# Second layer's preparation, first tile: the order of the receptance mix and the wait of ScalarE's first sigmoids

## The diff under test

VectorE mixes the receptance's blocks 4 and 6 first and signals each on a semaphore of its own. ScalarE waits for these two signals, runs the sigmoids of chunks 0 and 1 of the first tile, and waits for the whole receptance mix after that. In the first tile the sigmoids of chunk 1 so stand ahead of the evacuation of the key's chunk 0; the other tiles keep their order.

```diff
--- before.py
+++ after.py
@@ -1562,6 +1562,7 @@
         loaded = [st.sem(f"weights_loaded{s}") for s in range(2)]
         chunk_done, evacuated = st.sem("chunk_done"), st.sem("evacuated")
         u_ready, xx_ready, first_ready, mixed = (st.sem(n) for n in ("u_ready", "xx_ready", "first_ready", "mixed"))
+        rows_free = st.sem("sigmoid_rows_free")
         last_copied, shift_stored = st.sem("last_copied"), st.sem("shift_stored")
         v_stored = [st.sem(f"v_stored{s}") for s in range(2)]
         keep_in = st.sem("keep_loaded")
@@ -1802,8 +1803,10 @@
                     evacuate(("g", 0), n, lora[:, 1, chunk(n)], ACT.Sigmoid)
                 for n in range(NCH):
                     evacuate(("g", 1), n, lora_g2[:, chunk(n)], ACT.Sigmoid)
+                act.wait_ge(rows_free, 2)
+                sigmoids(0, 0)
+                sigmoids(0, 1)
                 act.wait_ge(mixed, MIXED["r"])
-                sigmoids(0, 0)
                 for j in range(KD):
                     b = j % 2
                     if j >= 2:
@@ -1812,7 +1815,7 @@
                     for n in range(NCH):
                         evacuate(("k", j), n, Kt[:, b, chunk(n)])
                         square(j, n)
-                        if n < 2:
+                        if n == 1 or (n == 0 and j):
                             sigmoids(j, n + 1)
                     decays(j)
                     norm_log(j, 0)
@@ -1853,6 +1856,15 @@
                     for k in range(KD):
                         op = dve.scalar_tensor_tensor(X[:, to, k, cols], XX[:, k, cols], mu[:, SIX.index(name), k:k + 1],
                                                       U[:, k, cols], ALU.mult, ALU.add)
+                    op.then_inc(mixed, 1)
+
+                def mix_receptance():
+                    first = (4, 6)
+                    for k in (*first, *(k for k in range(KD) if k not in first)):
+                        op = dve.scalar_tensor_tensor(X[:, 1, k], XX[:, k], mu[:, SIX.index("r"), k:k + 1], U[:, k],
+                                                      ALU.mult, ALU.add)
+                        if k in first:
+                            op.then_inc(rows_free, 1)
                     op.then_inc(mixed, 1)
 
                 def with_receptance(i):
@@ -1927,7 +1939,7 @@
                 dve.wait_ge(chunk_done, order.end(("a", 0)))
                 mix("k", 0)
                 dve.wait_ge(chunk_done, order.end(("g", 1)))
-                mix("r", 1)
+                mix_receptance()
                 dve.wait_ge(q["omka"], 1)
                 dve.wait_ge(keep_in, 16)
                 for i in range(KD):
```

## What the kernel has to compute

```python
prev = jnp.concatenate([shift_prev[:, None, :].astype(u.dtype), u[:, :-1]], axis=1)
xx = prev - u
xm = u[:, :, None, :] + xx[:, :, None, :] * p['rwkv_mu'][i]
xr, xw, xk, xv, xa, xg = [xm[:, :, j] for j in range(6)]
r = xr @ p['rwkv_wr'][i]
k = xk @ p['rwkv_wk'][i]
v = xv @ p['rwkv_wv'][i]
w = -jax.nn.softplus(-(p['rwkv_w0'][i] + jnp.tanh(xw @ p['rwkv_w1'][i]) @ p['rwkv_w2'][i])) - 0.5
...
a = jax.nn.sigmoid(p['rwkv_a0'][i] + (xa @ p['rwkv_a1'][i]) @ p['rwkv_a2'][i])
g = jax.nn.sigmoid(xg @ p['rwkv_g1'][i]) @ p['rwkv_g2'][i]
```

## Where the time went without the edit

| what | value |
|---|---|
| time, median of 3 runs | 3451.14 us (3449.41 to 3456.92) |
| the profiled execution: its time | 3448.62 us |
| the profiled execution: its span | 3446.9 us |
| mean granted clock of TensorE over the span | 0.964 |
| TensorE matmul busy | 3233.1 us, 94% of the span |
| VectorE busy | 1235.3 us, 36% |
| ScalarE busy | 904.9 us, 26% |
| ScalarE's idle time at line 1758 that the receptance mix (line 1854) ended | 9.5 us, once |

### Profiler output for the unedited kernel

The page is one execution under the profiler, slowest core; times in us unless marked ns, Lnnn a source line. Parts: engine busy times, 40 slices in busy tenths (PEclk is TensorE's granted clock), DMA queues, the critical chain, the costliest instruction groups (busy, mean ns, idle before and its releaser), DMA issues. The chain is left out here.

```text
span 3446.9 us, 66014 instructions
## 1 busy us (share of the span) xinstructions
PE 3233.1 (94%) x29038; PEld 2824.9 (82%) x29038; DVE 1235.3 (36%) x2117; ACT 904.9 (26%) x1667; POOL 562.8 (16%) x443
## 2 busy tenths in 40 slices
PE   8997888899999999899999799999898999999997
PEld 6995447799999999664666699997355999999996
DVE  5885544512121211614454444443333211111114
ACT  4122436411111111201545122221322211111112
POOL 1342112022221222000010111111000222122121
PEclk9998999999999999899999899998798999999998
DMA  2234542011111111031242422231200111111112
GB/s 104 63 80 128 166 135 76 26 53 46 47 46 40 53 38 46 28 94 39 96 145 102 101 50 50 50 58 52 109 0 25 44 43 49 43 47 52 37 50 69
DMA packets 176271, 222.42 MB, mean 65 GB/s; under 512 B 104915, under 2 KB 126164, under 8 KB 175476
## 3 DMA queue, kind: packets, MB, share of 16 engines
q1 hardware_dynamic: 163556, 174.42, 17.5%
q0 software_dynamic: 12432, 43.80, 3.5%
HBM read 180.63 MB, written 37.55 MB: 63 GB/s over the span
## 5 line engine op out<-in xcount | busy, mean ns | idle before, releaser
L2892 PE MATMUL f_out<-f_u_hi,f_weights_hi 128*128 128x352 f32 x2112 | 686.9, 325 | 26.3 <-POOL f_weights_lo L2867 25.4
L2893 PE MATMUL f_out<-f_u_lo,f_weights_hi 128*128 128x352 f32 x2112 | 679.9, 322 | 0.0
L2894 PE MATMUL f_out<-f_u_hi,f_weights_lo 128*128 128x352 f32 x2112 | 679.2, 322 | 0.0
L2867 POOL TENSOR_TENSOR f_weights_lo<-f_weights,f_weights_hi 128x1024 fp32r<-128x1024 f32 (+2 forms) x168 | 323.5, 1926 | 1558.6 <-ACT f_weights_hi L2914 1558.6
L1678 PE MATMUL rf_out<-rf_mixed,rf_weights 128*128 128x352 f32 (+2 forms) x1344 | 411.4, 464 | 17.4 <-DVE rf_mixed L1854 17.4
L2892 PEld LDWEIGHTS f_out<-f_u_hi,f_weights_hi 128*128 128x128 f32 x2112 | 398.2, 189 | 32.2 <-POOL f_weights_lo L2867 27.1
L2893 PEld LDWEIGHTS f_out<-f_u_lo,f_weights_hi 128*128 128x128 f32 x2112 | 399.3, 189 | 0.0
L2894 PEld LDWEIGHTS f_out<-f_u_hi,f_weights_lo 128*128 128x128 f32 x2112 | 398.2, 189 | 0.0
L1678 PEld LDWEIGHTS rf_out<-rf_mixed,rf_weights 128*128 128x128 f32 (+2 forms) x1344 | 245.4, 185 | 178.4 <-issue 48.1
L2975 DVE TENSOR_TENSOR f_product<-f_out,f_gate 128x352 f32<-128x352 f32 x132 | 69.2, 525 | 860.3 <-PE f_out L2894 857.7
L2892 PE MATMUL f_out<-f_inner_hi,f_weights_hi 128*128 128x352 f32 x1056 | 342.2, 324 | 4.0 <-DVE f_inner_lo L2986 4.0
(11 more groups left out here) (393 smaller groups left out, 4885.4 us busy)
## 6 DMA issues: line engine op xcount, KB each, us to landing
f_weights<-in_w_gu SPq DMA_DIRECT2D x88, 512.0 KB, 3.6
f_weights<-in_w_down SPq DMA_DIRECT2D x48, 256.0 KB, 2.6
rf_weights<-in_w_rkv SPq DMA_DIRECT2D x24, 512.0 KB, 4.5
f_weights<-in_w_down SPq DMA_DIRECT2D x32, 320.0 KB, 2.9
all_hT<-in_cache_k SPq DMA_DIRECT2D x32, 256.0 KB, 4.8
all_hT<-in_cache_k POOLq DMA_DIRECT2D x32, 256.0 KB, 4.3
all_hT<-in_cache_v SPq DMA_DIRECT2D x32, 256.0 KB, 4.1
all_hT<-in_cache_v POOLq DMA_DIRECT2D x32, 256.0 KB, 4.1
```

Of the source, the lines that this page charges most:

```text
L2867: pool.tensor_tensor(lo[:, s, :w], raw[:, s, :w], hi[:, s, :w].bitcast(F32), ALU.subtract).then_inc(lo_ready, 1)
L2892: pe.matmul(out, hi[:, s, w], x_hi, start=(k == 0), stop=False)
L2893: pe.matmul(out, hi[:, s, w], x_lo, start=False, stop=False)
L2894: last = pe.matmul(out, lo[:, s, w], x_hi, start=False, stop=(k == parts - 1))
```

## Expected

TensorE was taken to set the time where the change acts; 5.42 us of pause plus 2.81 us of slow clock make 8.2 us, so 3451.1 - 8.2 = 3443 us, range 3438.5 to 3448.

## On the chip

Change in run time: -0.24%.

The kernel with the change takes 3442.27 us (median of 10 runs, 3437.35 to 3450.65); the kernel before 3451.93 us (10 runs, 3446.62 to 3457.95). The ratio is 0.9976, 95% interval 0.9966 to 0.9986. That is 0.0024 x 3452 = 8.3 us less, with 4.8 to 11.7 us as the interval.

The account below looks back on a forecast made before the run.

Parts of the forecast that it names:

- The pause: First tile, TensorE idle between the first key chunk and the second chunk's small products: 5.42 us, said to go.
- The clock: Behind the pause, granted 0.51 over 6 us: small products 0.68 and next key chunk 2.13 us longer, 2.81 us to go.
- No new wait further on: Third chunk's small products near 1628.4 find banks freed by second sigmoids ending near 1624.6; receptance product needs full mix near 1635.
- Nothing gives it back: Whole 8.2 us lie on TensorE's path and nothing visible returns them: 3451.1 to 3443 us.
- The rival: Long busy stretch: clock dips later instead; six dips of 2.8 us give 3460 us, one moved dip 3446; slower 0.03.
- The chances: Whole kernel: faster by over 0.2% 0.60, within 0.2% 0.37, slower 0.03.
- the bound of 0.2%: Whole kernel's time: 6.9 us, the limit between faster and within; the forecast saving lies just beyond it.
- the two first cases: Whole kernel: faster by over 0.2%, at 0.60, and within 0.2%, at 0.37.

## Review

### Why the prediction was right

It said 3443 us (3438.5 to 3448), 8.2 us less than before; measured were 3442.27 us and, by the ratio, 8.3 us less (4.8 to 11.7). A second series of the same kernel gave 3442.3 us, 10.0 us less (6.6 to 13.5).

- **The main cause.** TensorE stood idle for 5.42 us in the first tile, because ScalarE held the first sigmoids back until all eight receptance blocks were mixed, and those sigmoids empty the two banks that the next small, low-rank products need. The first tile's sigmoids overwrite the normed input of only two blocks, 4 and 6, so they need only those two mixes. With the early wait the pause is gone, and the clock's fall behind it: from the first key product to the second tile's second set of small products it took 46.37 us before and 38.07 us after, 8.30 us less. The two terms below make 8.23 of it; the other 0.07 us is that, without a pause, the small products start 4.93 us after the key chunk of 5.00 us began. With the new order of the mix but the old wait, the pause was 5.42 us again and the kernel took 3451.27 us, ratio 0.9999. With ScalarE waiting for six of eight mixes the pause was 2.95 us and the ratio 0.9987.
- **The pause, said to be 5.42 us.** Right: the small products follow the key chunk without a wait. The first sigmoids were put at 2.5 us after the mix begins and came at 2.58.
- **The clock, said to give back 2.81 us.** Right: the granted clock behind the pause was 0.51 over 6 us before, and it was 1.00 in the same place after; four small products 0.86 us instead of 1.54, the second key chunk 5.00 instead of 7.13. By the Trainium skill, "TensorE: Matmul & The Clock Gate", Part 1, the section "What's actually happening", TensorE's clock has two states, 1.2 and 2.4 GHz; the traces agree, with 0.50 and 1.00 in the stretches that lie wholly at one level. This term varies: behind the same pause, with the new order alone, it was 2.49 us, as TensorE then worked for a shorter time at the low level: its mean granted clock up to the next small products was 0.69 over 8.21 us, against 0.66 over 8.53 us before.
- **No new wait further on.** Right: the third chunk's small products, which need the sigmoids of chunk 1, found their banks free, and the receptance product started 8.2 us after the whole mix had ended. With only the sigmoids of chunk 0 early and those of chunk 1 behind the whole mix, this is where a pause of 0.67 us appeared; the kernel then took 3445.09 us, ratio 0.9979. The prediction did not say how much each of the two moves brings: it is 7.56 us for chunk 0's sigmoids and 0.74 us for chunk 1's.
- **Nothing gives it back.** Right, although a single pair of profiles seems to say otherwise: the changed kernel's profiled span was 3446.4 us against 3446.9. It had lost 2.9 us ahead of the change and 4.7 us between the projections and the output projection. The 2.9 us are scatter between executions, as the code there is unchanged, and so is over half of the 4.7 us, since the same kernel, executed again, had 2.7 us of it less: over six profiled executions the layer's first projection started between 1442.8 and 1448.0 us, and the part behind took 576.4 to 582.8 us, longest in a kernel with the old wait, and 581.1 and 578.4 us in two executions of the changed kernel. A loss of 2 us or so there isn't excluded by these traces, but the two series of times, 8.3 and 10.0 us less where the stretch gives 8.3, show none. The rival, a later fall of the clock in the long busy stretch, did not come: it was 1.00 over 229 us.
- **The chances.** The saving was put just beyond the bound of 0.2%; measured it is 0.24%, and its interval of 0.14 to 0.34% holds the bound. Putting the two first cases close was what the size deserved.

### What to carry to other kernels

When one buffer is used again, wait for the readers of the rows that are overwritten and let those readers run first; a wait for the whole group was here a pause of 5.42 us on the engine that sets the time, though the engine that waited had plenty of idle time. Price a pause of TensorE with what its clock costs behind it: here 2.81 and 2.49 us on 5.42, and 1.69 us on 2.95. And judge a saving of 8 us in 3450 by the stretch that it acts on, which repeated within 0.4 us, and by many runs; the two profiled spans with the full pause, 3446.9 and 3456.4 us, differ by 9.5 us.

### What the hardware showed beyond what was expected

The clock fell also behind the pause of 2.95 us, with ScalarE waiting for six mixes, and there it fell only after TensorE had taken up work again: in the pause itself it was granted at 1.00, the four small products still took 0.86 us, and the key chunk behind them ran at 0.50, the 1.2 GHz level, between 1627 and 1630 us. In the kernel before, it fell inside the pause of 5.42 us, so the small products were slow already (1.54 us):

```profile
1627.00:1628.00 1.00, 0.00 (x0) 0.01 (x1) 0.00 (x0) 1.00 (x3) 0.00 (x0) 0.50 0.00 0
```

A pause of 0.67 us left the clock at 1.00. The Trainium skill, "TensorE: Matmul & The Clock Gate", the section "Why this matters for your kernels", advises against idle gaps of TensorE between bursts of matmuls, because they bring the lower level back; these traces agree for 2.95 and 5.42 us, with 1.69 and 2.81 us of loss.

Two equal pauses of 5.42 us lost 2.81 us (the kernel before) and 2.49 us (new order of the mix, old wait). The windows from the small products behind the pause to the next small products show where the difference lies; in order, the kernel before, the new order with the old wait, and the wait for six mixes:

```profile
1628.02:1636.55 8.53, 8.53 (x20) 4.58 (x21) 0.00 (x0) 1.80 (x4) 0.00 (x0) 0.66 0.00 0
```

```profile
1632.68:1640.89 8.21, 8.21 (x20) 4.41 (x20) 0.00 (x0) 1.80 (x4) 0.00 (x0) 0.69 0.00 0
```

```profile
1625.49:1632.91 7.42, 7.42 (x20) 4.15 (x21) 1.29 (x2) 1.94 (x4) 0.00 (x0) 0.77 0.00 0
```

An estimate from them, the length times the missing share of the clock, is 8.53 x 0.34 = 2.90, 8.21 x 0.31 = 2.55 and 7.42 x 0.23 = 1.71 us, near the 2.81, 2.49 and 1.69 us read from the durations. So the loss goes with the time that TensorE works at the low level, and not with the length of the pause; what made that time shorter in one of the two kernels with the same pause stays open.
